# Expanding the solved 16-blocks of a delta-rule solve on ScalarE instead of VectorE

### What does this kernel compute?

```python
lmat = jnp.where(strict, jnp.einsum('bhnid,bhnjd->bhnij', k_beta, k) * decay, 0.0)
tmat = lax.linalg.triangular_solve(lmat + eye, jnp.broadcast_to(eye, lmat.shape),
                                   left_side=True, lower=True)
u = jnp.einsum('bhnij,bhnjv->bhniv', tmat, v * beta[..., None])
...
v_new = u_c - jnp.einsum('bhid,bhdv->bhiv', w_c, s)
s = s * jnp.exp(g_last)[..., None, None] + jnp.einsum('bhid,bhiv->bhdv', k_dec, v_new)
```

### What was edited?

The eight scaled copies of the expansion become ScalarE instructions (`ACT.Copy` with the column as scale). ScalarE issues them after the exponentials `dL` of chunk `c+2` and before it empties phase X of chunk `c+1`. VectorE goes from the last row of its substitution straight to `coefficients`. What waited for VectorE's `Yx` (the first row of the next substitution, TensorE's phase X) waits for ScalarE's.

```diff
+                      early=two("sqk", "kd", "dL"), queries=["root"], expanded=["Yx"],
...
-                     base=[f"{w}{i}" for i in range(1, BASE) for w in ("m", "x")], expanded=["Yx"],
+                     base=[f"{w}{i}" for i in range(1, BASE) for w in ("m", "x")],
...
+            def expand(c):
+
+                DVE.wait(act, c, f"x{BASE - 1}")
+                PE.wait(act, c - 2, "y1")
+                for b in range(NB):
+                    last = scaled(x[:], Y[:, c % 2, :, BASE * b:BASE * b + BASE], member[:, b:b + 1])
+                ACTS.done(last, c, "Yx")
...
                 if live(c + 1):
+                    expand(c + 1)
                     PE.wait(act, c, "Y6")
                     evacuate(c + 1, "X", X)
...
                     if i == 1:
-                        own(c - 1, "Yx")
+                        ACTS.wait(dve, c - 1, "Yx")
...
-            def expand(c):
-
-                own(c, f"x{BASE - 1}")
-                PE.wait(dve, c - 2, "y1")
-                for b in range(NB):
-                    last = dve.tensor_scalar(Y[:, c % 2, :, BASE * b:BASE * b + BASE], x[:], member[:, b:b + 1], None, ALU.mult)
-                DVE.done(last, c, "Yx")
...
                     substitute(c + 1, range(BASE // 2 + 3, BASE))
-                    expand(c + 1)
...
                 if mid:
-                    dve(m, "Yx")
+                    act(m, "Yx")
```

More of the change, by code:

```diff
@@ L621, in delta_rule @@
         ACTS = Ledger(s, "act",
-                      early=two("sqk", "kd", "dL"), queries=["root"],
+                      early=two("sqk", "kd", "dL"), queries=["root"], expanded=["Yx"],
                       solve=two("X", "P4_", "P5_", "vb") + ["P6", "Y6"],
```

### What does the profiler show before the change?

One profiled execution on the slowest core, in us unless ns is written; L12 is line 12 of the kernel. 1 busy time (PEld: TensorE's weight loads), 2 busy tenths in 40 slices (PEclk: granted clock), 3 DMA queues, 4 the chain that ended last, 5 costly groups with the idle time before them and its releaser, 6 DMA issues. The chain is left out here.

```text
span 1215.5 us, 15734 instructions; the slowest of 8 cores (1194.4 to 1215.5 us)
## 1 busy us (share of the span) xinstructions
PE 1088.6 (90%) x6312; PEld 946.5 (78%) x6312; DVE 539.5 (44%) x1044; ACT 301.3 (25%) x716; POOL 183.9 (15%) x115
## 2 busy tenths in 40 slices
PE   6989999999999999999854988887998679999895
PEld 4758888888888888888844888777888668886895
DVE  5873134443333343332224667777775842221112
ACT  5631021211111111111022234344533522221001
POOL 4620000000000000000032244433321520000000
PEclk9989999999999999999976777789999779999998
DMA  8346333454353334444555623522110840000771
GB/s 227 108 121 184 90 89 100 126 127 129 92 126 89 89 90 124 126 124 109 123 141 131 142 60 72 124 71 71 38 38 19 207 160 1 1 1 1 255 270 40
DMA packets 75079, 128.74 MB, mean 106 GB/s; under 512 B 17632, under 2 KB 50336, under 8 KB 72704
## 3 DMA queue, kind: packets, MB, share of 16 engines
q1 hardware_dynamic: 63392, 114.56, 36.5%
q10 hardware_dynamic: 11616, 13.19, 3.1%
HBM read 110.97 MB, written 15.55 MB: 104 GB/s over the span
## 5 line engine op out<-in xcount | busy, mean ns | idle before, releaser
L487 PE MATMUL proj_acc<-proj_hn_hi,proj_w_hi 128*128 128x512 f32 (+1 forms) x672 | 269.6, 401 | 18.9 <-DVE proj_w_lo L382 13.2
L487 PE MATMUL proj_acc<-proj_hn_lo,proj_w_hi 128*128 128x512 f32 (+1 forms) x672 | 267.2, 398 | 0.0
L487 PE MATMUL proj_acc<-proj_hn_hi,proj_w_lo 128*128 128x512 f32 (+1 forms) x672 | 266.8, 397 | 0.0
L382 DVE TENSOR_TENSOR proj_w_lo<-proj_w_raw,proj_w_hi 128x512 fp32r<-128x512 f32 (+1 forms) x84 | 71.0, 852 | 261.0 <-ACT proj_w_hi L327 260.9
L487 PEld LDWEIGHTS proj_acc<-proj_hn_hi,proj_w_hi 128*128 128x128 f32 (+1 forms) x672 | 126.1, 188 | 52.0 <-issue 15.1
L487 PEld LDWEIGHTS proj_acc<-proj_hn_hi,proj_w_lo 128*128 128x128 f32 (+1 forms) x672 | 126.3, 188 | 31.5 <-issue 1.1
L487 PEld LDWEIGHTS proj_acc<-proj_hn_lo,proj_w_hi 128*128 128x128 f32 (+1 forms) x672 | 126.3, 188 | 30.3 <-issue 0.8
L327 ACT CAST proj_w_hi<-proj_w_raw 128x512 fp32r<-128x512 f32 (+1 forms) x84 | 50.6, 610 | 285.1 <-PE proj_acc L487 222.4
L531 PE MATMUL proj_acc<-proj_hn_own,proj_w_raw 128*128 128x147 f32 (+1 forms) x832 | 109.8, 291 | 3.2 <-DMA proj_w_raw<-in_w_tiles 3.2
L531 PEld LDWEIGHTS proj_acc<-proj_hn_own,proj_w_raw 128*128 128x128 f32 x832 | 108.7, 191 | 4.8 <-issue 3.4
L310 POOL COPY proj_tails<-proj_region 128x3 f32<-128x3 f32 x24 | 4.5, 188 | 507.1 <-DVE proj_region L415 507.1
(11 more groups left out here) (269 smaller groups left out, 1609.0 us busy)
## 6 DMA issues: line engine op xcount, KB each, us to landing
proj_w_raw<-in_w_tiles SPq DMA_DIRECT2D x96, 512.0 KB, 8.6
mixo_ring<-in_w_out_tiles SPq DMA_DIRECT2D x14, 1024.0 KB, 6.7
proj_region<-in_xT SPq DMA_DIRECT2D x16, 512.0 KB, 4.2
gdn_Lrep<-scratch_blocks SPq DMA_DIRECT2D x16, 512.0 KB
scratch_k<-proj_act_out ACTq DMA_DIRECT2D x8, 512.0 KB, 8.8
scratch_v<-proj_act_out ACTq DMA_DIRECT2D x8, 512.0 KB, 8.5
gdn_kv<-scratch_k SPq DMA_DIRECT2D x8, 512.0 KB, 6.9
gdn_kv<-scratch_v SPq DMA_DIRECT2D x8, 512.0 KB, 8.0
```

Source lines behind the costliest of these rows:

```text
L382: DVE.done(dve.tensor_tensor(w_lo[:, i % SPLIT, :, 0:n], raw_quarter(t, q)[:, :, 0:n], w_hi[:, i % SPLIT, :, 0:n].bitcast(F32), ALU.subtract),
L487: last = pe.matmul(acc_of(t, c)[0:n, :], w[:, i, k % QK, 0:n], h[:, k, cut(c)], start=(k == 0 and j == 0), stop=(k == KT - 1 and j == 2))
```

### What were the times without the change?

| what | before |
| --- | --- |
| median of three runs | 1221.46 us (1214.99 to 1288.08) |
| span of the profiled execution, slowest core (core 4) | 1215.5 us |
| spans of the eight cores | 1194.4 to 1215.5 us |
| TensorE busy | 1088.6 us (90%) |
| VectorE busy | 539.5 us (44%) |
| ScalarE busy | 301.3 us (25%) |
| GpSimd busy | 183.9 us (15%) |
| L974, the expansion, 64 instructions, first and last start | 666.9 and 907.8 us |

### What did the forecast say?

The prediction took TensorE to set the pace in the delta rule, idling for the expansion; 24 + 4 - 1 = 27 us off a base of about 1220 gave 1193 us, range 1181 to 1211 us.

### Faster or slower?

Change in run time: -1.4%.

The changed kernel takes 1206.01 us (median of 20 runs, 1191.95 to 1289.18) against 1221.59 us of the kernel before (20 runs): a ratio of 0.986, 95% interval 0.9834 to 0.9886. It is 1.4% faster, 16 to 17 us where 27 were forecast, and 1206 us lies inside the stated range. Faster by over 2% had been given the larger chance (0.60); the outcome is within 2% (0.36).

The account below looks back on a forecast made before the run.

Parts of the forecast that it names:

- 24 from the wait: TensorE's waits for the expansion in the delta rule's 8 slots: 24 of the 27.0 us counted as removed.
- 4 from the clock: TensorE's first 16 products behind the wait, 3.55 us against about 2.3 later: some 0.5 us a slot back, 4 in all.
- 1 for new waits: Next chunk's matrix: VectorE free 6 us earlier, so its DRAM round trip should not limit; 1 us allowed for new waits.
- the expansion lies on TensorE's path: Delta rule chunks: TensorE sets the pace and idles once in each of 8 slots until the expansion is there, 27.0 us.
- GpSimd's hold: VectorE's eight expansion copies, 7.07 us in the slot shown: read as held up by GpSimd's run of operations on SBUF.
- ScalarE's price: Eight scaled copies on ScalarE: 2.18 us in a row for same-size copies from PSUM, put at 2.3 us with a hand-over.
- 6.2 and 2.3 us: Expansion per chunk: VectorE's copies removed less ScalarE's copies added, so it is ready about 3.9 us earlier.
- The rival that GpSimd would hold ScalarE too: ScalarE's copies, held by GpSimd's traffic, take 7 us too, each slot pays a hand-over; about 1224 us, no separate chance given.
- that round trip: The next chunk's matrix going through DRAM: should not become the new limit, as VectorE is free 6 us earlier.

### Why was the prediction right in direction and too large in size?

The measured cause of the gain: GpSimd's products (2.35, 1.90 and 1.90 us a chunk) hold up VectorE operations that read and write only SBUF, so VectorE's expansion was stretched from 1.66 to about 7 us, on TensorE's path. On ScalarE it takes 2.58 us. What limited the gain is the same hold, passed on to VectorE's next operations. The kernel before with GpSimd's run moved behind VectorE's matrix, and the expansion left on VectorE, shows it: ratio 0.9674, more than twice the gain of the change. The forecast was 27 us (24 from the wait, 4 from the clock, less 1 for new waits); measured were 15.6 us between the medians. That 1206 us still lies in the range is owed to the width of the range, as one term of the sum failed.

Point by point:

- That the expansion lies on TensorE's path, and that GpSimd's hold is what stretched it: right. With the hold gone and nothing else changed, TensorE's wait fell from 27.0 to 1.9 us on the core profiled in detail.
- ScalarE's price, forecast at 2.3 us a chunk with hand-over: the copies took 2.58 us, and from the last solved row to their end it was 3.2 us in the slot compared. VectorE needed 7.1 us for that. The expansion came 3.9 us earlier there, as forecast, by luck: both sides of the subtraction, 6.2 and 2.3 us, were 0.9 us too small for this slot. The rival that GpSimd would hold ScalarE too did not come.
- 24 us of TensorE's wait for the expansion removed: measured 27.0 to 5.2, or 21.8 us, on core 4; as a mean of the eight cores 29.2 to 7.5.
- 4 us from a higher clock behind the shorter idle time: the right mechanism, somewhat too small. The 16 products behind the wait took 3.55 us before and 2.05 us after in the slots compared. On core 4, between the first and last turn of the expanded matrix, TensorE's idle time (span less busy) fell from 33.1 to 22.2 us and the span from 233.2 to 216.5. The remaining 5.8 us are shorter busy time (6.4 us on the mean of the cores), at a granted clock of 0.85 before and 0.88 after (window, us, TensorE busy and instructions, granted clock, DMA share, GB/s; before, then after):

```profile
675.80:909.00 233.20, 200.09 (x1603) 0.85 0.32 74
```

```profile
672.00:888.50 216.50, 194.26 (x1605) 0.88 0.33 81
```

- 1 us allowed for new waits, on the ground that VectorE would be free 6 us earlier for the next chunk's matrix: this step failed. It took all the time of the eight copies as freed, though the prediction itself read most of it as a hold by GpSimd. The hold belongs to GpSimd's run and stayed, on three operations of 8 columns (0.15 to 0.17 us before, 2.31, 1.82 and 1.82 us after). VectorE began the next matrix 6.0 us after the last solved row in place of 7.7, so it came free 1.7 us earlier in the slot compared. TensorE, no longer late, ran into it: on core 4 it waited 13.7 us for VectorE to add the new state, which frees a PSUM bank (15.8 us on the mean of the cores), against 0.8 us before.

With 13 to 15 us of new waits in place of 1, the forecast 27 us become 13 to 15, close to the measured 16. With the expansion on ScalarE and GpSimd's run held back until VectorE had finished the next matrix, those waits vanished and the kernel took 0.9719 of the time before. Adding the state earlier in VectorE's order, with the hold left in place, moved TensorE's wait from the state to the next matrix (9.1 us) and to the operand of a later product (14.8 us), made VectorE wait 25.0 us in place of 5.2 for the matrix's round trip through DRAM, and gained nothing: the delay is in VectorE, not in the bank. In the change alone that round trip did not become the limit, as the prediction said: VectorE waited 3.2 us for it on core 4, and 17.7 us before.

The Trainium skill, in "Perfetto Trace Analysis", section "Optimizing Scalar/DVE Operations", says that moving work to ScalarE may make sense if VectorE is saturated. Here VectorE was busy 44% of the span, and some of that was being held. The move helped for another reason, and made no measurable difference once the hold was gone (delta rule 272.7 us on ScalarE, 271.9 us on VectorE).

### What carries over to other kernels?

When short VectorE operations show durations many times their usual, and each ends a few hundredths of a microsecond after a GpSimd operation, the cost belongs to GpSimd's schedule: moving the victims to another engine hands the hold to the next in line. First try to move GpSimd's run into a stretch in which VectorE works from PSUM or waits; here one added wait on GpSimd gained over twice what the move gained. And when a wait is taken off a critical engine, count what stood behind it by its own earliest time, not by the busy time that was removed.

### What did the runs show of the hardware?

- The hold admits one VectorE operation for each GpSimd product, however short it is: three copies of 128x128 and three operations of 128x8 were held alike. GpSimd's own products kept their 2.35 and 1.90 us in either case.
- It did not touch VectorE's additions with one input in PSUM. In the changed kernel two of them ran while GpSimd multiplied, from 771.42 to 775.63 us, at their usual 0.69 us:

```profile
771.42 1.90 POOL L796 TENSOR_TENSOR gdn_Sd<-gdn_S,gates_egl 128x1024 f32<-128x1024 f32 x1 [3.36 <-DVE gdn_S L1040]
...
773.27 2.36 POOL L763 TENSOR_TENSOR gdn_C<-gdn_lmat,gdn_level 128x1024 f32<-128x1024 f32 x1
...
773.84 0.69 DVE L930 TENSOR_TENSOR gdn_X<-gdn_X,gdn_b 128x512 f32<-128x512 f32 x1 [0.20 <-PE gdn_b L1116]
...
774.73 0.69 DVE L930 TENSOR_TENSOR gdn_X<-gdn_X,gdn_b 128x512 f32<-128x512 f32 x1 [0.21 <-PE gdn_b L1116]
```

- Nor did GpSimd's power operation of 2.90 us hold anything: beside it VectorE's products with two inputs in SBUF took 0.27 us (the changed kernel with the state added first, core 4):

```profile
747.31 2.90 POOL L785 TENSOR_TENSOR gdn_rs<-gdn_sse,gdn_mhalf 128x16 f32<-128x16 f32 x1 [16.17 <-DVE gdn_sse L934]
...
748.35 0.27 DVE L974 TENSOR_TENSOR gdn_prod<-gdn_Lrep,gdn_x 128x104 f32<-128x104 f32 x1
```

The Trainium skill, in "SBUF — State Buffer", section "SBUF: two separate sides", says that VectorE and GpSimd share one pair of SBUF ports as an exclusive lock. By that section a VectorE operation takes it in a two-port mode, or with two SBUF inputs if GpSimd's operation reads SBUF; whichever engine starts first has it for the whole instruction, and ScalarE never waits for it. The held operations of 128x8 with two SBUF inputs, the free additions from PSUM and ScalarE's 2.58 us agree with it; in which mode VectorE ran the expansion no run shows. The power operation does not agree: it lasted 2.90 us in the profile, whose GpSimd spans are rough, and VectorE's two-input products ran beside it in their usual time. The measurement decides; how long that operation uses the ports was not tried.
